# A two-block transformer on one core: other banks, copy places and reading orders in both blocks, and the second block's features transposed and multiplied in another order

**Trace summary.** One profiled execution on the slowest core, in us unless ns is written; L12 is line 12 of the kernel. 1 busy time (PEld: TensorE's weight loads), 2 busy tenths in 40 slices (PEclk: granted clock), 3 DMA queues, 4 the chain that ended last, 5 costly groups with the idle time before them and its releaser, 6 DMA issues.

```text
span 1717.0 us, 19165 instructions
## 1 busy us (share of the span) xinstructions
PE 1649.6 (96%) x7463; PEld 1256.0 (73%) x7463; DVE 1082.3 (63%) x1684; ACT 717.0 (42%) x1105; POOL 0.2 (0%) x4
## 2 busy tenths in 40 slices
PE   6999999999999999999999989999999998999998
PEld 5465577888875655688888777878887877778885
DVE  8677587867655764884545566864546767655445
ACT  1133343434321333433434345753436755643445
POOL 0000000000000000000000000000000000000000
PEclk9998999999999999999999999799999997999999
DMA  9756356878654623556555752145556451444641
GB/s 355 287 197 221 122 184 243 296 260 288 228 210 159 245 91 105 184 196 224 169 201 167 243 158 74 50 148 187 181 192 224 143 185 49 148 147 150 218 164 45
DMA packets 218538, 314.98 MB, mean 183 GB/s; under 512 B 22468, under 2 KB 147788, under 8 KB 218320
## 3 DMA queue, kind: packets, MB, share of 16 engines
q1 hardware_dynamic: 217760, 313.63, 52.8%
q10 hardware_dynamic: 688, 0.13, 0.0%
HBM read 312.70 MB, written 1.05 MB: 183 GB/s over the span
## 4 chain that ended last, share of the span: by engine, by line
PE 85%; DVE 11%; ACT 2%; issue 1%; DMA 1%; SPq 0%; DVEq 0%; ACTq 0%
PE psum L592 18%; PE psum L593 18%; PE psum L594 18%; PE psum L528 10%; PE psum L1001 3%; DVE gring_parts L1315 2%; PE psum L1199 2%; DVE tmp L1318 2%; PE psum L599 2%; DVE arena L1318 2%; PE psum L645 1%; PE psum L548 1%; PE psum L549 1%; PE psum L550 1%; PE psum L568 1%; PE psum L569 1%
## 5 line engine op out<-in xcount | busy, mean ns | idle before, releaser
L594 PE MATMUL psum<-arena_parts,hT_parts 128*128 128x512 f32 x896 | 353.5, 394 | 0.0
L1315 DVE TENSOR_TENSOR gring_parts<-gring,arena_parts 128x2048 fp32r<-128x2048 f32 (+1 forms) x125 | 278.9, 2271 | 50.5 <-ACT arena_parts L2336 50.0
L2336 ACT ACTIVATE arena_parts<-gring 128x2048 fp32r<-128x2048 f32 (+1 forms) x125 | 231.5, 1905 | 0.4
L1315 DVE TENSOR_TENSOR arena_parts<-psum,ex_parts 128x256 fp32r<-128x256 f32 x106 | 44.6, 421 | 281.1 <-ACT ex_parts L2336 280.9
L528 PE MATMUL psum<-gring,hT 128*128 128x512 f32 (+1 forms) x448 | 199.0, 597 | 10.1 <-ACT arena L2336 3.4
L2336 ACT ACTIVATE ex_parts<-psum 128x256 fp32r<-128x256 f32 x106 | 40.5, 383 | 394.2 <-PE psum L645 394.2
L592 PE MATMUL psum<-arena_parts,o_cat_parts 128*128 128x512 f32 x512 | 204.2, 399 | 0.0
L593 PE MATMUL psum<-gring_parts,o_cat_parts 128*128 128x512 f32 x512 | 202.7, 396 | 0.0
L594 PEld LDWEIGHTS psum<-arena_parts,hT_parts 128*128 128x128 f32 x896 | 168.7, 188 | 39.7
L592 PE MATMUL psum<-arena_parts,ex_parts 128*128 128x512 f32 x424 | 177.3, 418 | 0.3 <-DVE arena_parts L1315 0.3
L593 PE MATMUL psum<-gring_parts,arena_parts 128*128 128x512 f32 x448 | 176.5, 394 | 0.0
(11 more groups left out here) (260 smaller groups left out, 2372.5 us busy)
## 6 DMA issues: line engine op xcount, KB each, us to landing
gring<-in_w_ffn_in SPq DMA_DIRECT2D x44, 1024.0 KB, 8.3
gring<-in_w_ada SPq DMA_DIRECT2D x20, 2048.0 KB, 9.7
gring<-in_w_in SPq DMA_DIRECT2D x16, 2048.0 KB, 12.5
gring<-in_w_gate SPq DMA_DIRECT2D x32, 1024.0 KB, 7.4
gring<-in_w_up SPq DMA_DIRECT2D x32, 1024.0 KB, 9.8
dring<-in_w_down SPq DMA_DIRECT2D x32, 1024.0 KB, 5.0
dring<-in_w_ffn_out SPq DMA_DIRECT2D x22, 1024.0 KB, 4.9
gring<-in_w_out SPq DMA_DIRECT2D x8, 2048.0 KB, 7.8
```

The source lines that it names most:

```text
L594: return nc.tensor.matmul(ps, lo, w, start=False, stop=stop)
L1315: return nc.vector.tensor_tensor(o, a, b, op)
L2336: return nc.scalar.activation(o, a, ACT.Copy)
```

**Starting point.**

| what | before |
|---|---|
| median of 3 runs (lowest, highest) | 1717.24 us (1715.53, 1719.72) |
| the profiled execution's own time | 1718.83 us |
| its span in the profile | 1717.0 us |
| PE busy (matmul) | 1649.6 us, 96% of the span |
| DVE busy | 1082.3 us, 63% |
| ACT busy | 717.0 us, 42% |

**Task.**

```python
# first block, each layer
h = x * (1.0 + sc_m) + sh_m                 # modulation by columns
(aq, ak, av, iq, ik, iw, rq, rk, rv, rg,
 mq, mk, mv, mo, mi, mf) = jnp.split(h @ w_in, SPLIT_POINTS, axis=-1)
o_a = dsa_attention(rope(aq), rope(ak), av, rope(iq), rope(ik), iw)   # index scores, top 64, softmax
o_b = head_norm(retention_chunkwise(rope(rq), rope(rk), rv)) * silu(rg)
o_c = head_norm(sigmoid(mo) * mlstm_chunkwise(silu(conv(mq)), silu(conv(mk)), mv, mi, mf))
mix = jnp.concatenate([o_a, o_b, o_c], axis=-1) @ w_out
# second block, each layer
h = rmsnorm(x, g_pre_mix)
a_q, a_k, a_v, b_u, b_v, c_q, c_k, c_v = jnp.split(h @ w_in, split_at, axis=-1)
y_a = diff_attention(a_q, a_k, a_v, lam, ...)   # 6 heads: two softmaxes, their difference, a head norm -> columns 0:384
y_b = b_u * (layer_norm(b_v) mixed over tokens) # -> columns 384:640
y_c = window_gqa(c_q, c_k, c_v, sinks)          # 6 heads over a window -> columns 640:1024
y = jnp.concatenate([y_a, y_b, y_c], axis=-1) @ w_out
x = x + rmsnorm(y, g_post_mix)
```

**Modification.** First block:

- The `idx` product takes its eight rows of features in the order 0, 4, 1, 5, ... and waits for each row by itself, where it waited for all of them; VectorE and ScalarE signal each row.
- The second tile of `rqk` goes to bank 6 instead of 5, and the sums of modulation 8 and 9 go to bank 5 instead of 6.
- VectorE reads the sum of modulation 7 and does the rope of `rqk` tile 0 before the last `conv`. ScalarE's exponential of `grow` (`erow`) moves from step 4 to step 3, ahead of `att_exp(5)`, and each step's copies stand ahead of its exponential.

Second block:

- The `cqk` features are multiplied at steps 4, 5, 7, 8 instead of 3, 5, 7, 8. The last pair's transpose has bank 5 instead of 4.
- VectorE reads the `diff` sums of a tile (`diff_read`) at steps 6 and 11 ahead of the next `pair_in`, where it did so after it at step 6 and before it at step 12; `cqk` feature 0 is read ahead of `pair_in(9)`, `gate_norm` is split over steps 8 and 9, and `diff_norm(0)` stands at step 12 instead of 10. In layer 0 the rest of `aq`'s first half is made earlier. ScalarE copies `buv` tile 0 ahead of the third exponential, and takes the root for `diff_norm(1)` after the last pair's copy.
- At the end `win_out(1)` comes before `diff_norm(1)`. The features are transposed, split and multiplied in the order of `MIX_ORDER` (columns 512 to 1023 first), and the first output product does all passes with the rounded part before those with the rest.

```diff
 PAIR_SLOTS = 3
-FEATURE_STEPS = (3, 5, 7, 8)
+FEATURE_STEPS = (4, 5, 7, 8)
+MIX_ORDER = (2, 3, 0, 1)
 
...
 
-        def wait_features(name, t):
-            pe.wait_ge(vector_done, V.at(T, (name, t, 0)))
-            pe.wait_ge(scalar_done, A.at(T, (name, t, 1)))
+        def product_as_modulated(ps, t, w, n):
+            for k in (0, 4, 1, 5, 2, 6, 3, 7):
+                if k < 4:
+                    pe.wait_ge(vector_done, V.at(T, ("hT", t, 0, k)))
+                else:
+                    pe.wait_ge(scalar_done, A.at(T, ("hT", t, 1, k)))
+                last = nc.tensor.matmul(ps[:, 0:n], hT[:, k, t * P:(t + 1) * P], w[:, k, 0:n], start=k == 0, stop=k == KT - 1)
+            return last
 
...
                     pe.wait_ge(G.sem(stage, name), G.level(stage, name))
+                ps = take((name, t), V if name in ("idx", "aq", "ak") else A)
                 if name == "idx":
-                    wait_features("hT", t)
-                    pe.sem_inc(waited)
-                ps = take((name, t), V if name in ("idx", "aq", "ak") else A)
-                token_product(ps, t, gslot(stage, name), N_IDX if name == "idx" else N).then_inc(tensor_done, T.step((name, t)))
+                    last = product_as_modulated(ps, t, gslot(stage, name), N_IDX)
+                else:
+                    last = token_product(ps, t, gslot(stage, name), N)
+                last.then_inc(tensor_done, T.step((name, t)))
 
...
                         pe.wait_ge(G.sem(stage, name), G.level(stage, name))
-                    take((name, t), V if name == "rqk" else A, 5)
+                    take((name, t), V if name == "rqk" else A, 6 if (name, t) == ("rqk", 1) else 5)
                 last = token_product(bank(T, (name, t)), t, gslot(stage, name), N, range(4 * q, 4 * q + 4))
...
                     if l == 0:
-                        mix_sum(8, 6)
+                        mix_sum(8, 5)
                 if s == 7:
...
                     if l == 0:
-                        mix_sum(9, 6)
+                        mix_sum(9, 5)
 
...
                 pe.wait_ge(scalar_done, A.at(T, (tag, "exp", s)))
-                ps = take((tag, "PT", s), A, 4)
+                ps = take((tag, "PT", s), A, 5 if i == len(PAIRS) - 1 else 4)
                 for b in range(2 * TT):
...
             places = (0, 1, 6, 7)
+            pe.wait_ge(vector_done, V.at(T, "o_cat"))
+            transposed_mix(MIX_ORDER[:2], V, places)
             pe.wait_ge(vector_done, V.at(T, "o_mix"))
-            transposed_mix(range(2), V, places)
-            pe.wait_ge(vector_done, V.at(T, "o_cat"))
-            transposed_mix(range(2, 4), V, places)
+            transposed_mix(MIX_ORDER[2:], V, places)
             for t in range(TT):
...
                     ps = take(("wo", t, h), V, 2 + 2 * t + h)
-                    for q in range(2):
-                        if t == 0:
-                            wait_weights(f"wo{h}", q)
-                            if h == 0:
-                                pe.wait_ge(vector_done, V.at(T, ("oTlo", 2 * q + 1)))
-                        last = half_tokens(ps, t, f"wo{h}", h_hi[1], q)
+                    if t or h:
+                        for q in range(2):
+                            if t == 0:
+                                wait_weights("wo1", q)
+                            last = half_tokens(ps, t, f"wo{h}", h_hi[1], q)
+                    else:
+                        row, rest = rounded_row("wo0"), g_rest(stage, "wo0")
+                        ks = [k for g in MIX_ORDER for k in (2 * g, 2 * g + 1)]
+                        for k in ks:
+                            if k % 2 == 0:
+                                pe.wait_ge(scalar_done, A.at(T, ("oThi", k // 2)))
+                            nc.tensor.matmul(ps, h_hi[1][:, 0, k, :], row(k), start=k == ks[0], stop=False)
+                            nc.tensor.matmul(ps, h_hi[1][:, 0, k, :], rest[:, k, 0:N], start=False, stop=False)
+                        for k in ks:
+                            if k % 2 == 0:
+                                pe.wait_ge(vector_done, V.at(T, ("oTlo", k // 2)))
+                            last = nc.tensor.matmul(ps, h_lo[:, k, 0:P], row(k), start=False, stop=k == ks[-1])
                     last.then_inc(tensor_done, T.step(("wo", t, h)))
...
                 if shift is None:
-                    ts(o, a, scale[:, k:k + 1], None, ALU.mult).then_inc(vector_done, V.step((name, t, 0) if k == 3 else None))
+                    ts(o, a, scale[:, k:k + 1], None, ALU.mult).then_inc(vector_done, V.step((name, t, 0, k)))
                 else:
-                    ts(o, a, scale[:, k:k + 1], shift[:, k:k + 1], ALU.mult, ALU.add).then_inc(vector_done, V.step((name, t, 0) if k == 3 else None))
+                    ts(o, a, scale[:, k:k + 1], shift[:, k:k + 1], ALU.mult, ALU.add).then_inc(vector_done, V.step((name, t, 0, k)))
+            V.also((name, t, 0))
             V.also(("read", (tag, t, 0)))
...
                     conv(2)
+                    columns_of(7)
+                    rope_chunk("rqk", 0, 2 * NR)
                     conv(3)
-                    rope_chunk("rqk", 0, 2 * NR)
-                    columns_of(7)
                 if s == 6:
...
                 scaled(1)
+                chunk_rest(stage, "aq", 0, 384)
             parts_low("xT", "hT", 1, g_mix, h_hi[1])
-            for q in range(2):
+            for q in range(1 if l == 0 else 0, 2):
                 chunk_rest(stage, "aq", q, 384)
...
 
-            def gate_norm():
-                dve.wait_ge(scalar_done, A.at(V, ("vn", "sqrt")))
-                nc.vector.reciprocal(rstd[:, TT:2 * TT], rstd[:, 0:TT]).then_inc(vector_done, V.step())
-                dve.wait_ge(vector_done, V.now())
-                for t in range(TT):
-                    ts(vn[:, t, :], buv[:, t, GW:2 * GW], agg[:, 2 * t:2 * t + 1], rstd[:, TT + t:TT + t + 1], ALU.subtract, ALU.mult).then_inc(vector_done, V.step())
+            def gate_norm(t):
+                if t == 0:
+                    dve.wait_ge(scalar_done, A.at(V, ("vn", "sqrt")))
+                    nc.vector.reciprocal(rstd[:, TT:2 * TT], rstd[:, 0:TT]).then_inc(vector_done, V.step())
                     dve.wait_ge(vector_done, V.now())
-                    tt(vn[:, t, :], vn[:, t, :], glnrow[:, 0, :], ALU.mult).then_inc(vector_done, V.step())
-                    dve.wait_ge(vector_done, V.now())
-                    tt(vn[:, t, :], vn[:, t, :], glnrow[:, 1, :], ALU.add).then_inc(vector_done, V.step(("vn", t)))
-                    dve.wait_ge(vector_done, V.now())
+                ts(vn[:, t, :], buv[:, t, GW:2 * GW], agg[:, 2 * t:2 * t + 1], rstd[:, TT + t:TT + t + 1], ALU.subtract, ALU.mult).then_inc(vector_done, V.step())
+                dve.wait_ge(vector_done, V.now())
+                tt(vn[:, t, :], vn[:, t, :], glnrow[:, 0, :], ALU.mult).then_inc(vector_done, V.step())
+                dve.wait_ge(vector_done, V.now())
+                tt(vn[:, t, :], vn[:, t, :], glnrow[:, 1, :], ALU.add).then_inc(vector_done, V.step(("vn", t)))
+                dve.wait_ge(vector_done, V.now())
 
...
             for i in range(len(PAIRS)):
-                if i == 12:
-                    diff_read(1)
+                if i in (6, 11):
+                    diff_read(i // 11)
+                if i == 6:
+                    features("cqk", cT2, 0, 2, HD ** -0.5, 2)
                 if i + PAIR_SLOTS < len(PAIRS):
...
                     gate_moments()
-                if i in (6, 8):
-                    features("cqk", cT2, i // 2 - 3, 2, HD ** -0.5, 2 if i == 6 else 1)
-                if i == 6:
-                    diff_read(0)
+                if i == 8:
+                    features("cqk", cT2, 1, 2, HD ** -0.5, 1)
                 if i in (6, 12):
                     diff_var(i // 6 - 1)
-                if i == 8:
-                    gate_norm()
-                if i == 10:
+                if i in (8, 9):
+                    gate_norm(i - 8)
+                if i == 12:
                     diff_norm(0)
...
                 if i in (13, 14, 15):
-                    quarter_rest("wo0", i - 13)
+                    quarter_rest("wo0", MIX_ORDER[i - 13])
                 if i == 15:
...
                     win_out(0)
-            diff_norm(1)
-            V.also("o_mix")
             win_sums(1)
...
             V.also("o_cat")
-            for g in range(KT // 2):
-                if g == 2:
-                    quarter_rest("wo0", 3)
+            diff_norm(1)
+            V.also("o_mix")
+            for n, g in enumerate(MIX_ORDER):
+                if n == 2:
+                    quarter_rest("wo0", MIX_ORDER[3])
                 dve.wait_ge(scalar_done, A.at(V, ("oThi", g)))
...
                 if shift is None:
-                    activate(o, a, ACT.Copy, scale=scale[:, k:k + 1]).then_inc(scalar_done, A.step((name, t, 1) if k == KT - 1 else None))
```

(27 more changed lines are left out.)

**After the run.** The kernel now needs 1.2% less time.

| | before | after |
|---|---|---|
| median beside each other (lowest, highest; runs) | 1718.48 us (1715.53, 1719.77; 4) | 1697.97 us (1693.36, 1698.27; 4) |
| ratio, 95% interval | | 0.988 (0.9863 to 0.9897) |
| span in the profile | 1717.0 us | 1696.0 us |
| mean granted clock in the profile | 0.975 | 0.984 |

The kernel is about 20 us faster. With 22 later runs of the kernel before its median is 1716.32 us (1713.09 to 1721.05), so the profiled execution of before, at 1718.83 us, is one of its slower ones, and against that median the gain is 18.4 us.

A forecast was written before the change was run, and what follows sets the result against it. The prediction took TensorE to bound the kernel: 5 us from the first block plus 6 from the second less 1 at the tail, 10 us off 1717.24 us, given as 1707.5 us, range 1701 to 1715 us.

The forecast's parts named there:

- TensorE's path sets the end: Whole kernel: TensorE bounds every stretch the change touches, busy 96% of the span, with 85% of the chain of waits.
- the change can only shorten waits: Whole kernel: no product is taken away, so only the small waits between TensorE's products can shrink.
- First block, 5 us back of 8.1: First block: bank 6 for the second `rqk` tile and the product starting on its first column return 5 of 8.1 us.
- Second block, 6 us back of 10.5: Second block: waits of values (5.7 us), scores (2.8) and features (2.0) give 6 us back, as VectorE gets no less work.
- could move the result by a few us either way: Attention stretches: TensorE's granted clock could shift the result by a few us in either direction.
- the prediction's path to the other side: Second block: earlier VectorE reads delay `pair_in` and exponentials, saved waits return at transposes, tail's loss stays; ends near 1720 us.
- The tail, 1 us lost: End of attention: first transposes await the last window read, 1.8 us idle in all; split output passes hide about 0.8.

**Why the prediction was wrong.**

**The main cause of the measured outcome.** The kernel went from 1718.5 to 1698.0 us (ratio 0.988). The main cause is that TensorE, which bounds it, executed the same 7463 instructions in 15.1 us less time, at a mean granted clock of 0.984 instead of 0.975, while its idle time fell by only 5.9 us. Waits in the middle of stages of small products were removed or moved, and half-speed stretches that stood beside some of them went too. Two edits were isolated, worth 5 to 6 us each. One is VectorE's reading of the `diff` sums (and of the first `cqk` features) ahead of the next pair's input. With that alone undone the kernel took 1703.6 us: a wait of 1.87 us came back in each layer, and the stretch behind it ran at a granted clock of 0.85 and 0.87 instead of 1.00. The other is VectorE's rope of the first `rqk` tile ahead of the last convolution. With that and the bank of the second tile undone the kernel took 1702.7 us, and a wait of 2.27 us came back. The other half of the gain was not isolated.

**That TensorE's path sets the end: right. That the change can only shorten waits: wrong.** The chain of work that ended last is TensorE's for 85% after as before, and the count of its instructions is the same. But the same instructions took 15.1 us less, which no sum over waits holds.

**First block, 5 us back of 8.1: right in size, in part by luck.** With the first block's edits alone the kernel took 1708.9 against 1716.3 us, by the ratio 6 us less (3 to 9). The prediction gave most of this to bank 6 for the second `rqk` tile, against waits of 3.4 us for ScalarE and 3.0 us for VectorE. The ScalarE waits stood in layer 0 ahead of two other products, which stay in bank 5. They are gone in all six traced kernels in which ScalarE makes its copies ahead of its exponential, also in the two with the second `rqk` tile in bank 5, so bank 6 didn't remove them; ScalarE's new order is the likely cause, which no run isolates, and one product waits 1.8 us for its weights there instead. Of the 3.0 us, the bank accounts for a wait of 0.8 us: with the old bank put back that wait returned and the kernel took 1696.5 us, no difference. Only with the rope of the first tile put back behind the last convolution as well did the 2.27 us wait return, and the kernel took 1702.7 us. Bank 5 was free late because its reader came late in VectorE's program, and an earlier reader cured it without a second bank. (In layer 0's mixing the traces don't tell what the bank is worth: 98.7 us with the old bank, 97.2 us in the changed kernel, and 100.5 us in another kernel with the same first block.) The `idx` product that starts on its first columns gave 1.8 us in layer 1 (from the first transposes there to the end of both tiles: 11.5 us before, 9.8 after). The prediction had one wait of 1.7 us there; two waits of 1.7 and 1.6 us shrank to 0.8 and 0.7 us.

**Second block, 6 us back of 10.5: this is the step that failed.** By the ratios of the times the second block gave about 14 us (11 by the medians), in the traces 11.7 us. There the part before the last six pairs gave 13.5 us: 0.9 us in each layer ahead of the first values, 3.1 us in each over the first six pairs, 2.8 and 2.7 us over the next six; the last six gave 0.5 and 2.3 us of it back. The prediction counted only waits, and discounted them because VectorE gets no less work. About the waits it was even too hopeful. From 19 us ahead of the first pair's values to the end of the first output products TensorE idled 15.0 us in both layers together before and 15.1 us after: TensorE's wait for the scores grew from 2.8 to 3.9 us, and 7.0 us of waits for ScalarE appeared at the transposes. That is the prediction's path to the other side, each saved wait coming back later, and yet the same part took 10.8 us less. What was left out was the clock. Over the second six pairs of layer 0 TensorE idled 2.4 us before and 2.8 us after, and the stretch fell from 23.75 to 20.93 us, because its busy time fell from 21.3 to 18.2 us at a granted clock of 1.00 instead of 0.86. The sentence that the clock "could move the result by a few us either way" gave it no place in the sum; here it followed a wait that the change removes. The Trainium skill, on the page "TensorE: Matmul & The Clock Gate", Part 1, says that a gate sets the array's clock by how busy it has been recently. The traces here agree for the wait ahead of the seventh pair's values: four profiled kernels have it and show a half-speed stretch beside it in both layers, four don't and show none over the six pairs behind it.

**The tail, 1 us lost: the new wait is right, the net is not settled.** The first transposes now wait 0.8 us per layer for the last window read (0.9 forecast). With the old end put back the output product waited 0.9 us per layer instead, where the prediction had the new order hide 0.4. So by waits alone the new end costs about nothing. The stretch from the last pairs to the output product was 0.6 and 0.4 us shorter with the old end, but at a clock of 0.86 against 0.82, and another kernel with the new end was shorter still in layer 1. The kernel's time, 1699.4 us with the old end against 1698.0, does not show a difference.

**The sum.** 1717.24 less 10 is 1707.2 us, which the forecast gave as 1707.5; the 0.3 us change nothing.

**What the clock is worth depends on who bounds the stretch.** The same program for the last six pairs ran at clock 0.50 in one trace, took 16.44 us and left TensorE no idle time; at 0.80 in another it took 15.15 us, and TensorE idled 3.7 us of it, waiting for ScalarE. So 5 us of clock were worth 1.3 us of time. In layer 1 it took 16.19 us at 0.58 and 16.93 us at 0.70. There most of the clock that came back was turned into waits, and the 15.8 us of clock between the traces before and after are not 15.8 us of time. Over the 22 runs of the kernel before, the granted clock went from 0.974 (1721.05 us) to 0.985 (1713.09 us): 0.011 of 1717 us is 19 us of clock, for 8 us of time, less than half.

**What stays open.** How the gain splits between idle time and clock over all executions was not measured; each kernel has one trace, and the one of the kernel before is of one of its slower executions. What decides which wait brings the clock down is not known. With the rope put back the clock was at 1.00 right after the 2.27 us wait, and fell in the next stretch. A new wait of 1.97 us ahead of scores in the changed kernel has a half-speed stretch begin 1.6 us behind it in one layer and 9.4 us behind it in the other. With the 2.27 us wait filled with 20 transposes in the kernel before the clock stayed up in its trace, but the median moved only from 1716.3 to 1714.1 us (ratio 0.999, 0.9979 to 1.0001).

**What to carry to other kernels.**

Where TensorE bounds a stage of small products with short waits between them, a wait can cost more than its length: look at the granted clock right behind it, and at the same stretch's busy time when the clock is full. Then ask who would bound the stretch at full clock, because where another engine does, half speed costs little and regained speed mostly turns into waits. When a bank is free too late, look first at where its reader stands in its own engine's program, before giving the product another bank.

**What the runs showed of the hardware.**

The same program spreads over 8 us (1713.09 to 1721.05) on one core, and the spread goes with the granted clock of the execution (0.985 to 0.974). Half-speed stretches also moved between traces in code that was the same: behind the first block's mixing in layer 1 the same products took 63.69 us at a granted clock of 0.97 in the kernel before and 62.77 us at 1.00 in the changed kernel, with a wait of 2.0 us in both. One part of the first block's layer 0 took 95.1 us at a granted clock of 0.95 in the changed kernel and 98.5 us at 0.93 with the old end of the second block put back, which touches nothing there; 1.8 us of this are busy time and 1.6 us waits. The Trainium skill, on the page "TensorE: Matmul & The Clock Gate", Part 1, says that the gate's activity monitor runs free of the kernel, so that the point of change varies from run to run; the traces here show such a variation, and none of them shows what sets it.
